# Splitting attention's values on VectorE, with GpSimd's bias sums behind that split

### What does this kernel compute?

```python
s_nb = jnp.einsum('bqhd,bkhd->bhqk', q_r, kb).astype(jnp.float32) * scale + bias.astype(jnp.float32)
s_nb = jnp.where(band_mask, s_nb, -jnp.inf)
s_cx = jnp.einsum('bqhd,bchd->bhqc', qp_r, k_ctx).astype(jnp.float32) * scale
probs = jax.nn.softmax(jnp.concatenate([s_nb, s_cx], axis=-1), axis=-1).astype(v.dtype)
return (jnp.einsum('bhqk,bkhd->bqhd', probs[..., :n_nb], vb)
        + jnp.einsum('bhqc,bchd->bqhd', probs[..., n_nb:], v_ctx))
...
x = x + g_mix * rmsnorm(merge_branches(y_na, y_hy, gl, *out_params), norm_mix_post[layer])
```

### Which lines change?

Who splits the values, and what GpSimd waits for.

GpSimd's two subtractions for the low part of the values (128 x 4096 and 64 x 512 elements) become two subtractions of VectorE, put behind its splits of the keys. GpSimd's first sum, that of halo bias and mask, waits until both are done; the sums of the units follow it as before.

```diff
             last.then_inc(zeroed, 1)
             pool.wait_ge(const_in, 16 * 5)
+            pool.wait_ge(v_split, 2)
             nc.gpsimd.tensor_tensor(bias_h[:, CTX:], bias_h[:, CTX:], mask_h[:, :], ALU.add).then_inc(halo_bias, 1)
             for u in range(UNITS):
-                if u == 2:
-                    for at, t in value_parts:
-                        pool.wait_ge(split_v, 1)
-                        nc.gpsimd.tensor_tensor(v_lo[at, t, :], v_raw[at, t, :], v_hi[at, t, :].bitcast(F32), ALU.subtract).then_inc(v_split, 1)
                 pool.wait_ge(bias_in[u % 2], 16 * (u // 2) + 16)
                 nc.gpsimd.tensor_tensor(bias[:, u % 2, CTX:], bias[:, u % 2, CTX:], mask[:, u % TILES, :], ALU.add).then_inc(masked, 1)
...
             for n in range(K_SPLIT, len(parts)):
                 split_low(n)
+            for at, t in value_parts:
+                dve.wait_ge(split_v, 1)
+                nc.vector.tensor_tensor(v_lo[at, t, :], v_raw[at, t, :], v_hi[at, t, :].bitcast(F32), ALU.subtract).then_inc(v_split, 1)
```

### What does the profiler show before the change?

The page is one execution under the profiler, slowest core; times in us unless marked ns, Lnnn a source line. Parts: engine busy times, 40 slices in busy tenths (PEclk is TensorE's granted clock), DMA queues, the critical chain, the costliest instruction groups (busy, mean ns, idle before and its releaser), DMA issues. The chain is left out here.

```text
span 1074.7 us, 13071 instructions; the slowest of 8 cores (1052.9 to 1074.7 us)
## 1 busy us (share of the span) xinstructions
PE 910.7 (85%) x4950; PEld 725.8 (68%) x4950; DVE 712.3 (66%) x1000; ACT 401.8 (37%) x667; POOL 453.4 (42%) x236
## 2 busy tenths in 40 slices
PE   5698479999995899998697996699889499997995
PEld 1122248878883466666597985378769399997995
DVE  5759676878855889996685877567460659666003
ACT  0359453432311322210332104145324366665332
POOL 0058673213000157774123203423044279886782
PEclk9889679999996999999799997589989699999998
DMA  6935820200003423121937773012264145554451
GB/s 179 292 130 154 297 79 1 79 1 1 1 1 90 173 87 117 59 65 54 294 125 221 210 230 122 22 56 67 90 215 118 40 157 180 188 183 157 154 180 40
DMA packets 54663, 131.86 MB, mean 123 GB/s; under 512 B 6269, under 2 KB 12037, under 8 KB 54535
## 3 DMA queue, kind: packets, MB, share of 16 engines
q1 hardware_dynamic: 49591, 119.22, 35.2%
q10 hardware_dynamic: 5010, 11.81, 3.4%
HBM read 122.48 MB, written 5.77 MB: 119 GB/s over the span
## 5 line engine op out<-in xcount | busy, mean ns | idle before, releaser
L1208 POOL TENSOR_TENSOR ring_w_lo<-ring_w_raw,ring_w_hi 128x1024 fp32r<-128x1024 f32 x74 | 180.2, 2445 | 89.3 <-ACT ring_w_hi L1203 88.9
L134 PE MATMUL hyin_acc<-hyin_act_hi,hyin_w_hi 128*128 128x512 f32 x256 | 103.3, 404 | 7.3 <-DVE hyin_act_lo L758 6.3
L1203 ACT ACTIVATE ring_w_hi<-ring_w_raw 128x1024 fp32r<-128x1024 f32 x74 | 78.1, 1058 | 82.8 <-DMA ring_w_raw<-in_w_up 37.1
L134 PE MATMUL up_acc<-ffn_hi,ring_w_hi 128*128 128x258 f32 x352 | 101.3, 288 | 6.8 <-DVE ffn_lo L2190 5.3
L136 PE MATMUL hyin_acc<-hyin_act_hi,hyin_w_lo 128*128 128x512 f32 x256 | 100.9, 394 | 0.0
L135 PE MATMUL hyin_acc<-hyin_act_lo,hyin_w_hi 128*128 128x512 f32 x256 | 100.9, 394 | 0.0
L136 PE MATMUL up_acc<-ffn_hi,ring_w_lo 128*128 128x258 f32 x352 | 100.5, 286 | 0.0
L135 PE MATMUL up_acc<-ffn_lo,ring_w_hi 128*128 128x258 f32 x352 | 100.5, 286 | 0.0
L979 PE MATMUL hy_own<-hy_x_own,hy_w_own 128*128 128x260 f32 x320 | 74.6, 389 | 4.4 <-DMA hy_w_own<-in_w_in 4.4
L979 PEld LDWEIGHTS hy_own<-hy_x_own,hy_w_own 128*128 128x128 f32 x320 | 61.8, 194 | 21.3 <-issue 6.7
L297 POOL TENSOR_TENSOR filt_ksum<-filt_ksum,filt_kabs 128x512 f32<-128x512 f32 x32 | 44.1, 1379 | 69.4 <-ACT filt_kabs L438 67.8
(11 more groups left out here) (389 smaller groups left out, 2486.5 us busy)
## 6 DMA issues: line engine op xcount, KB each, us to landing
ring_w_raw<-in_w_up SPq DMA_DIRECT2D x44, 512.0 KB, 3.2
loc_wm_and_sum<-in_w_mod SPq DMA_DIRECT2D x64, 256.0 KB, 4.1
ring_w_raw<-in_w_down SPq DMA_DIRECT2D x22, 512.0 KB, 3.4
hy_w_own<-in_w_in SPq DMA_DIRECT2D x20, 512.0 KB, 4.0
filt_wm<-in_w_mod SPq DMA_DIRECT2D x8, 1024.0 KB, 11.0
hy_kc<-scratch_kc SPq DMA_DIRECT2D x9, 512.0 KB, 5.5
att_bias<-in_rpb SPq DMA_DIRECT2D x16, 288.0 KB, 2.7
x_group<-in_x SPq DMA_DIRECT2D x4, 1024.0 KB, 13.7
```

The lines of the kernel that those rows point to most:

```text
L134: nc.tensor.matmul(out, w_hi, x_hi, start=first, stop=False)
L1203: self.nc.scalar.activation(self.hi[:, slot, :, :], self.raw[:, slot, :, :] if there is None else there, ACT.Copy).then_inc(self.hi_done, 1)
L1208: self.nc.gpsimd.tensor_tensor(self.lo[:, slot, :, :], self.raw[:, slot, :, :] if there is None else there, self.hi[:, slot, :, :].bitcast ...
```

### What were the times without the change?

| what | us |
|---|---|
| time, median of 3 runs (lowest to highest) | 1077.47 (1072.65 to 1077.61) |
| the profiled execution's own time | 1076.45 |
| its span on the slowest core (core 3) | 1074.7 |
| spans of the other cores | 1052.9 to 1070.8 |
| busy: TensorE matmul / VectorE / GpSimd / ScalarE | 910.7 / 712.3 / 453.4 / 401.8 |

### Did it help?

Change in run time: -1.0%.

| | before | after |
|---|---|---|
| time, median of 7 runs each, us | 1076.99 | 1065.83 |
| ratio of after to before | | 0.9898, 95% interval 0.9864 to 0.9931 |
| span of the profiled execution, mean of its 8 cores | 1064.2 | 1054.6 |
| VectorE / GpSimd busy on the slowest core (core 3, then core 1) | 712.3 / 453.4 | 697.4 / 440.2 |
| start of attention to its first value product, 8 cores | 33.1 to 34.6, mean 33.9 | 24.4 on each |

The kernel is faster by 1.0%, about 11 us; the interval allows 7.4 to 14.6. One run of after, at 1132.27 us with one die at a much lower clock, is left out of the comparison. The last line of the table is the measure used from here on: from VectorE's first split in attention (`kx_lo`) to TensorE's first product of the halo's values, read in the trace of each core; the text calls it the stage.

What follows compares the result with a forecast made beforehand. VectorE was taken to set the pace at attention's start, its key splits stretched by GpSimd; halo logits' inputs ready at about 677 instead of 685.2, so 1077.5 - 8.2 gives 1069.3 us; predicted 1069, between 1063 and 1075.

Steps and rivals of the forecast that it cites:

- Key splits about 4.1 us, ended by GpSimd's silence: At attention's start, VectorE's four key splits take about 4.1 us instead of 18.05 with GpSimd silent, ending near 668.4.
- Value split on VectorE about 5.5 us, once ScalarE has the high values: In attention, high values ready at 668.85; VectorE's value split, four times 1.23 plus about 0.6 us, ends near 674.4.
- Halo bias at most 2.77 us: After the value split, GpSimd's halo bias sum takes at most its earlier 2.77 us, ending at about 677.
- TensorE done about 11.7 us after the first key split: Before the halo logits, TensorE runs its four chunks without gaps from 665.4 and ends near 676.
- Nothing behind it is longer: Behind the halo logits nothing takes longer: the value split has left GpSimd, and units' bias sums precede their readers.
- Every core keeps its gain: Cores share no waits, so each should keep its gain, perhaps giving a few tenths back to merge's weight loads.
- The strongest way to the other side: Something else stretches attention's key splits: still ending at 682.3, halo bias 5 us later, 1082.8 us; slower by over 0.5%: 0.03.

### Why was the prediction right, and what it mis-sized?

The main cause of the gain is shown: before, VectorE's subtractions in front of attention's halo logits stood still while GpSimd's bias sums and its split of the values ran, and with GpSimd silent the four key splits took 3.83 us instead of 18.05. The stage from attention's first split to its first value product fell on all eight cores, in the mean from 33.9 to 24.4 us, by 9.5 us; the mean span of the eight cores in the profiled executions fell by 9.6 us (1064.2 to 1054.6), and the median of the slowest core by 11.2 us. What the last number has above 9.5 us lies within its interval of 7.4 to 14.6 us, and no other stretch of the traces changed by more than 0.7 us in the mean of the cores. The 9.5 us are made of 2.0 us on the way to the first key split, 8.3 us from there to the halo logits and 0.9 us lost behind them. The forecast, a gain of 8.2 us and a time of 1069 us, had only the middle part. That its 8.2 is so near to the 8.3 is in part luck: two of its terms were too large, and the core that it read had lost more time in this part than four of the others.

Point by point, on the core whose rows the prediction used:

- *Key splits about 4.1 us, ended by GpSimd's silence.* 3.83 us. With only a wait added to the kernel before, and the value split left to GpSimd, they took the same 3.83 us; with one more GpSimd subtraction of 5.91 us beside them in the changed kernel, one split of 1.02 us took 6.56. By the Trainium skill, SBUF — State Buffer, "Who interferes with whom", a VectorE instruction with two SBUF inputs contends with a GpSimd instruction that reads SBUF, and the port pair that the two engines share is an exclusive lock. The traces agree: the longest key split before lasted 11.0 us, to 0.9 us after GpSimd's 8.81 us instruction had ended, and GpSimd's own halo bias took 2.77 us beside VectorE and 1.93 without.
- *Value split on VectorE about 5.5 us, once ScalarE has the high values.* 5.02 us, starting 0.78 us after VectorE was free, as ScalarE was last.
- *Halo bias at most 2.77 us.* 1.93 us. The 2.77 of before already held some of the waiting that the change takes away. These two terms of the sum were over-sized by 0.5 and 0.8 us, and so the halo logits came 9.2 us earlier against the first key split on that core, where 8.2 were forecast. At the value product its gain was 8.8 us (33.1 to 24.4). The other cores gained 9.1 to 10.2. Before the change GpSimd's sums had on four of them held VectorE already on the way to the first key split, 7.5 to 9.0 us against 4.5 with the change; on the other three the halo logits came 21.8 to 22.8 us after the first key split, against 20.9 on the core that the forecast read. One core's rows did not show that.
- *TensorE done about 11.7 us after the first key split.* It was done after 9.5 us. Without the gaps its granted clock rose from 0.50 to 1.00 on the way, its 416-column matmuls going from 0.55 to 0.35 us; the forecast had kept the pace of before, and its 4.7 us for the last two chunks should be 4.83 by its own rows (680.36 to 685.19). TensorE was not the last input, so this moved nothing.
- *Nothing behind it is longer.* This step failed in part: from the start of the halo logits to the value product it took 8.2 us on each core with the change and 7.1 to 7.9 before, mean 7.3. On core 3 TensorE now stands idle 3.73 us before the first unit's scores (1.66 before), and its first matmul after the gap took 0.58 us against 0.38; its granted clock was 0.50 from there to the value product. About 0.9 us of the gain went back there.
- *Every core keeps its gain.* Yes: rest of attention, merge and the feed-forward took 376.7 us in the mean of the cores before and 375.9 after (78.4 + 33.0 + 265.3 and 77.9 + 32.9 + 265.1). The few tenths that the merge might have taken back did not show.
- *The strongest way to the other side: the key splits are stretched by something else than GpSimd, and the kernel takes 1082.8 us.* Excluded by the added GpSimd subtraction and by 3.83 us in each kernel where GpSimd was silent.

How the gain divides: the wait alone, with GpSimd still splitting the values afterwards, gave 8.0 us of the stage; the move of the values to VectorE alone, with GpSimd's sums as early as before, gave 8.6 us in the mean; both together 9.5. The two parts overlap, since each takes the long GpSimd instruction out of the way of the key splits. What stays open is the total of either part alone. On the chip where they ran, the wait alone measured a ratio to the kernel before of 0.9976 (0.9921 to 1.003), which allows no gain as well as one of 8.5 us; the spans of its cores with a granted clock of at least 0.925 were 5.6 us shorter than those of the kernel before, with a standard error of about 1.7. The move alone measured 0.988 (0.9763 to 0.9998), too wide to tell 8 us from 9.5.

### What carries over to other kernels?

When a short VectorE instruction has a maximum ten times its minimum in the trace, look at what GpSimd runs at that moment before blaming VectorE's load: in these traces the excess was what GpSimd still had to run back to back, up to 10 us. Put the long GpSimd work behind the critical VectorE instructions with a wait, even where the data would allow it earlier; here a wait with no work moved gave 8.0 of 9.5 us in the stage. The wait has a price: the 1.93 us sum that the halo logits need now stands behind the 5.02 us value split, for no reason of data. With the wait at the key splits and the values left to GpSimd, the logits started 9.1 to 10.3 us after the first key split instead of 11.7, but there VectorE had no value split ahead of them, and it lost the time behind them. Whether an earlier wait would pay with the values on VectorE was not run.

### What did the runs show of the hardware?

- The price of the conflict to VectorE is set by what GpSimd still has to run and not by the size of VectorE's instruction. A copy of 64x8 elements, 0.17 us alone, took 4.63 us and ended 0.03 us after three GpSimd sums of 4.7 us together; a normalisation of 16x1088 elements, 0.78 us alone, took 5.86 and ended 0.6 us after the last of GpSimd's two value subtractions. It did not get in between the two.
- It also holds up instructions with a single SBUF tensor input, as these two. By the Trainium skill, SBUF — State Buffer, "Who interferes with whom", `cast` and `tensor_scalar` can, when their operands meet its conditions, enter a mode that uses two ports, and then contend with GpSimd; that these two were held up agrees with it.
- The halo logits, which read PSUM and SBUF, were not touched: 0.41 and 0.57 us at 670.10 to 671.5, while GpSimd's bias sums ran from 670.03 to 672.79, and the same 0.41 and 0.57 with GpSimd idle before the change.
- GpSimd's memsets, which read nothing, held up nothing: before the change they ran until 661.07 beside VectorE's subtraction of 128x1024, which took 1.23 us at 659.79, and one of 128x1040 took the same 1.23 us at 662.08 with GpSimd idle.
- GpSimd's subtraction with the same tensor as both inputs and an f32 result took 5.91 us for 128x3328, 1.78 ns per element of a partition; with two tensors and an fp32r result it took 8.81 us for 128x4096, 2.15 ns. Which of the differences makes it faster was not tried.
- The rest of attention took between 74.3 and 80.4 us on different cores of the same kernels. On core 3 it was 80.3 us at a mean granted clock of 0.89 before and 74.3 us at 0.98 after; core 5 after took 80.3. A comparison of one core alone would so have shown 6 us that are not the change's.
